# Loading the first chunk of condition weights ahead of the latent weights, and splitting the latent weights later on VectorE

## The diff under test

The load of the latent weights moves behind the first chunk of condition weights in the queue, so that the four x tiles and that chunk go ahead of it. On VectorE the wait for the latent weights, their cast and the first half of their split move behind the second hidden layer's sums and the first chunk's modulation; the second half of the split follows at once.

```diff
-            sp.dma_start(w_lat_raw, T["w_lat"]).then_inc(wlat_in, 16)
             for t in range(4):
                 x_first(t)
             for i in range(4):
+                if i == 1:
+                    sp.dma_start(w_lat_raw, T["w_lat"]).then_inc(wlat_in, 16)
                 for r in range(2):
                     sp.dma_start(wm[i][r], T["w_mod"][i, :, 4 * r:4 * r + 4, :]).then_inc(wm_in[i], 16)
...
             for t in range(4):
                 normalise(t)
+            hidden_sums(1)
+            modulation(0)
             dve.wait_ge(wlat_in, 16)
             link(nc.vector.tensor_copy(w_lat[0], w_lat_raw))
-            hidden_sums(1)
             latent_weights_lo(0)
-            modulation(0)
             latent_weights_lo(1)
             for e in range(2):
                 layer_input(e)
```

## What the kernel has to compute

```python
def rmsnorm(x, g):
    y = xf * lax.rsqrt(jnp.mean(xf * xf, axis=-1, keepdims=True) + EPS)
    return (y * g.astype(jnp.float32)).astype(x.dtype)

def ada_params(cond, w_mod, b_mod):
    mod = jax.nn.silu(cond) @ w_mod + b_mod
    shift, scale, gate = jnp.split(mod[:, None, :], 3, axis=-1)
...
    h = jnp.sin(z @ w1.astype(f32) + b1.astype(f32))      # Hyena filters
    h = jnp.sin(h @ w2.astype(f32) + b2.astype(f32))
...
    hp = rmsnorm(xp, norm_g[i]) * (1.0 + sc_p) + sh_p
    hs = rmsnorm(xs, norm_g[i]) * (1.0 + sc_s) + sh_s
...
    proj = h @ w_in
    u_a, g_a, cq, ckv, krope, g_b = jnp.split(proj, SPLIT_E, axis=-1)
```

## Baseline

| what | value |
|---|---|
| time, median of 3 runs | 1331.81 us (1331.32 to 1332.24) |
| the profiled execution | 1333.06 us, its span 1331.1 us |
| TensorE busy | 1267.6 us, 95% of the span |
| VectorE, ScalarE, GpSimd busy | 771.7, 407.0, 218.0 us |
| VectorE's first modulation starts | 30.46 us, after 2.18 us idle that TensorE ended |
| VectorE's second modulation starts | 36.91 us, after 2.09 us idle that TensorE ended |
| the latent weights' load | 2176 KB, 9.0 us from issue to landing |

### Its profile

The page is one execution under the profiler, slowest core; times in us unless marked ns, Lnnn a source line. Parts: engine busy times, 40 slices in busy tenths (PEclk is TensorE's granted clock), DMA queues, the critical chain, the costliest instruction groups (busy, mean ns, idle before and its releaser), DMA issues.

```text
span 1331.1 us, 16854 instructions
## 1 busy us (share of the span) xinstructions
PE 1267.6 (95%) x6322; PEld 1004.8 (75%) x6322; DVE 771.7 (58%) x1133; ACT 407.0 (31%) x711; POOL 218.0 (16%) x163
## 2 busy tenths in 40 slices
PE   5997999999998989799999999999999999999997
PEld 2897999999963456565555555578899999999886
DVE  5532747474763697867777878854423333334653
ACT  2643211212132113244444434545441111112321
POOL 1113000000034000044454455500000000000000
PEclk9998999999999989899999999999999999999999
DMA  8321343434250021500000000132121101113411
GB/s 359 139 88 68 114 148 121 148 115 146 97 202 12 32 102 42 180 7 7 1 30 0 24 0 18 34 114 81 64 94 34 34 33 33 33 34 127 189 48 64
DMA packets 33182, 106.99 MB, mean 80 GB/s; under 512 B 4043, under 2 KB 8335, under 8 KB 31216
## 3 DMA queue, kind: packets, MB, share of 16 engines
q1 hardware_dynamic: 31408, 99.30, 21.1%
q10 hardware_dynamic: 1728, 7.08, 1.4%
HBM read 89.66 MB, written 16.66 MB: 80 GB/s over the span
## 4 chain that ended last, share of the span: by engine, by line
PE 56%; DVE 9%; issue 3%; ACT 1%; DMA 0%; DVEq 0%; POOLq 0%; SPq 0%; POOL 0%; ACTq 0%
PE bank L573 21%; PE bank L1057 14%; PE bank L926 6%; PE bank L951 4%; PE bank L819 2%; DVE amax_part L1926 2%; PE bank L1129 2%; PE bank L907 2%; DVE amax_part L1928 1%; PE bank L885 1%; PE bank L962 1%; DVE SCR L1959 1%; PE bank L1139 1%; PE bank L836 1%; PE bank L1050 1%
## 5 line engine op out<-in xcount | busy, mean ns | idle before, releaser
L573 PE MATMUL bank<-H_r,WR_r 128*128 128x384 f32 x1728 | 352.1, 336 | 1.4 <-DVE H_r L2104 1.2
L573 PEld LDWEIGHTS bank<-H_r,WR_r 128*128 128x128 f32 x1728 | 303.0, 188 | 3.0 <-DVE H_r L2104 1.5
L573 PE MATMUL bank<-H_r,SCR_r 128*128 128x384 f32 x480 | 161.0, 335 | 0.0
L2259 POOL TENSOR_TENSOR fw<-fw,SCR 128x1024 f32<-128x1024 f32 x54 | 131.3, 2431 | 65.4 <-ACT SCR L1495 64.7
L1495 ACT ACTIVATE SCR<-bank 128x512 f32<-128x512 f32 x144 | 83.4, 598 | 108.2 <-PE bank L926 80.5
L573 PE MATMUL bank<-H_r,WX_r 128*128 128x384 f32 x384 | 99.3, 339 | 6.9 <-ACT SCR L1388 3.7
L2186 POOL TENSOR_SCALAR ssq<-ssq 128x1 f32<-128x1 f32 (+1 forms) x31 | 7.7, 247 | 542.4 <-ACT bank L1188 453.2
L573 PEld LDWEIGHTS bank<-H_r,SCR_r 128*128 128x128 f32 x480 | 90.5, 189 | 0.0
L1057 PE MATMUL bank<-KV_r 128*128 128x512 f32 x256 | 80.9, 392 | 0.0
L951 PE MATMUL bank<-SCR 128*64 128x512 f32 x288 | 78.7, 616 | 0.0
L573 PEld LDWEIGHTS bank<-H_r,WX_r 128*128 128x128 f32 x384 | 69.8, 190 | 8.4 <-ACT SCR L1388 4.6
(11 more groups left out here) (330 smaller groups left out, 2170.9 us busy)
## 6 DMA issues: line engine op xcount, KB each, us to landing
LATS<-w_mod_in SPq DMA_DIRECT2D x32, 512.0 KB, 3.4
SCR<-w_in_in SPq DMA_DIRECT2D x20, 512.0 KB, 3.5
SCR<-x_sample_in SPq DMA_DIRECT2D x16, 512.0 KB, 7.7
H<-w_mod_in SPq DMA_DIRECT2D x8, 1024.0 KB, 20.2
WR<-w_io_in SPq DMA_DIRECT2D x16, 512.0 KB, 3.4
sp_rows<-SCR SPq DMA_DIRECT2D x9, 512.0 KB, 2.6
KV<-sp_rows SPq DMA_DIRECT2D x9, 512.0 KB, 7.6
H<-w_oe_in SPq DMA_DIRECT2D x2, 2048.0 KB, 14.0
```

The lines of the kernel that those rows point to most:

```text
L573: last = nc.tensor.matmul(out, l, r, start=(n == 0), stop=(n == len(pairs) - 1))
L2259: ptt(p_acc, pT[0] if kt == 1 else p_acc, pT[kt % 3], ALU.add).then_inc(p_added, 1)
```

## A guess before measuring

TensorE was taken as the bound from the first latent matmuls on; these start 0.9 us later, the 2.05 us gain outweighed by 4.85 us of VectorE work after slack: 1331.81 + 0.9 = 1332.7 us, range 1331.0 to 1334.6.

## Timing with the edit

Run time stayed within half a per cent, up by 0.24%.

The changed kernel took 1334.53 us (1332.62 to 1336.39) against 1331.32 us (1329.65 to 1332.87) for the kernel before, timed beside it: 3.2 us more, ratio 1.0024, 95% interval 1.0017 to 1.0032. The profiled execution took 1334.89 us, its span is 1333.0 us, 1.9 us above that of before. Busy times hardly moved (TensorE 1268.7 us, VectorE 771.8 us), so the difference is one of order and clock. A ratio with its interval is taken over all executions of both kernels; it need not be the quotient of the two medians.

A forecast was written before the change was run, and what follows sets the result against it.

The forecast's parts named there:

- The gain from the earlier x: Kernel start: x lands some 5 us sooner, so the sine, second hidden layer and first modulation start 2.05 us earlier.
- VectorE's reduction: Before the first sine: the sine waits for this VectorE work, done at 16.92 us; the squares end near 14.
- The loss on VectorE: Before the first two layer inputs: cast (2.42) and first split (2.43) delay the second input from 34.82 to 37.62 us.
- TensorE's slack: Before the first latent matmuls: the old slack of 1.9 us is used up by the later second layer input.
- a gap near 2.8 us: On TensorE before the first latent matmuls: the wait for the second layer input, which might let the clock fall.
- The net wait of 0.9 us: First latent matmuls start near 37.66 instead of 36.73 us, 0.9 us later; nothing afterwards wins this back.
- the chance that the gap lets TensorE's clock fall: At the gap before the latent matmuls: 2 or 3 us more, above the sum; no separate chance given.
- The strongest way to the other side: Latent matmuls find their input earlier, cast and split hidden in a wait: 2.05 us stays, 1329.8 us; faster by over 0.2%: 0.07.

## Afterwards

### Why the prediction was right in its direction and short in its size

The main cause of the measured 3.2 us is the order on VectorE. Moved alone, with the loads left as before, it made the kernel 5.6 us slower (1337.13 against 1331.51 us, ratio 1.0040, 1.0027 to 1.0053). The load moved alone made it 2.1 us faster (1329.43 us, ratio 0.9986, 0.9977 to 0.9995). Together they come to 3.5 us.

The prediction was 0.9 us more, 1332.7 us, with a range of 1331.0 to 1334.6. The measured 1334.53 us lies at the very end of that range, and inside it by luck: the kernel before came out 0.5 us lower when it was timed again beside the change (1331.32 us) than the 1331.81 us that the sum started from, and 3.2 us on top of that would be 1335.0. A time within 0.2% had been given 0.79 and a slower one 0.14; with a ratio of 1.0024, 1.0017 to 1.0032, the less likely of the two was measured, though not clear of the border.

- **The gain from the earlier x was sized right.** The prediction said that x would land so early that the sine waits only for VectorE's reduction and starts 2.05 us sooner. It started at 16.95 instead of 19.00 us, and the load moved alone brought 2.1 us (0.7 to 3.1 by its interval).
- **The loss on VectorE was found, at the right place.** The prediction said that cast and first split, 4.85 us together, leave VectorE's idle time and stand between the first modulation and the layer inputs, that this eats up TensorE's slack, and that a gap near 2.8 us opens before the first latent matmuls. The gap was 2.87 us, and VectorE's second layer input ended it.
- **The net wait of 0.9 us holds only for like clocks.** The sum let the pair start at 37.66 us; it started at 36.36. The sum took TensorE's times from an execution of before in which the first chunk's products and the transposes behind them took 3.64 and 1.83 us; in the changed kernel they took 3.04 and 1.09 us, 1.3 us less for the same matmuls. That the clock had risen earlier is read from these durations alone, as the granted clock reads 1.00 there in both. In the second profiled execution of the change the two took 3.64 and 1.09 us and the pair started at 36.96 us; with the 1.83 us it would be 37.70 (an estimate from these rows).
- **The step that failed is the clock, which the prediction kept out of the sum.** It named the chance that the gap lets TensorE's clock fall, for 2 or 3 us more, but only as the upper end of its range. In each of three profiled executions with the gap (two of the change, one of the order alone) the granted clock fell to about half, 1.2 GHz, and the first latent pair took 5.5 to 5.7 us instead of 3.2. A size of 2.3 us belonged in the sum, which put it at nothing: 0.9 for the wait and 2.3 for the clock make 3.2 us, as measured (2.3 to 4.3 us by the interval). That the two come out so exactly is in part luck, since both sizes are read from single executions.
- **That the clock and not the loads slowed the pair is shown.** With dummy matmuls in the gap the clock stayed at 1.00, and the pair took 3.2 us beside 413 GB/s of loads, against 5.5 us beside 409 GB/s without them.
- **What stays open is how much of the median is the clock's.** Filling the gap moved the ratio from 1.0024 to 1.0019 with the whole change and from 1.0040 to 1.0029 with VectorE's order alone, some 0.7 and 1.5 us. Both go the right way, but the intervals overlap, and both are less than the 2.3 and 2.6 us by which the filled kernels' chunk behind the pair began earlier (40.42 against 42.70 us in the execution with a first chunk of 3.64 us too, and 41.86 against 44.44). In both filled executions the clock stayed low longer at the first projection (0.54 and 0.55 over 15 us, against 0.66 in the five others), which gave 1.3 to 1.5 us back. That this happens in most filled executions is not shown. Later waits moved single executions by as much: in the filled one a load of the next layer's weights, landing late at 971 us, cost 1.5 us.

The strongest way to the other side, that the whole gain stays and the kernel gets 2 us faster, was what happened with the load moved alone: it needed cast and split to stay ahead of the first modulation.

### What to carry to other kernels

Work that fills an idle stretch of an engine is free only there: before it is moved behind a wait, look at what the engine does next and who waits for it. Here the reordering of the loads was worth 2.1 us and the reordering of VectorE's work, made beside it, cost 5.6; the two should be tried apart. When a sum ends with a new gap of some 3 us on TensorE, take the slower clock behind it into the sum and not only into the range. When the clock is mended at one place, look at the next place where it falls before counting the gain.

### What the runs showed of the hardware

A gap of 2.87 us on TensorE, after some 15 us of matmuls (the last 0.95 us of them eight records of two columns each), was enough for the granted clock to fall from 2.4 to 1.2 GHz, already within the gap (granted clock 0.72, 0.88 and 0.83 over the gap in the three executions), and the latent pair behind it ran almost wholly at the lower level (0.53, 0.50 and 0.50). The 0.3 us waits left by the dummy matmuls did not do it. With the gap filled, the granted clock around the first projection, 75 us later, was 0.54 and 0.55 over 15 us, against 0.66 in the five executions without a fill.

By the durations, where the clock first rises differs between executions of nearly the same start (the granted clock reads 1.00 there in all of them): the first condition chunk, 16 matmul records, took 3.64, 3.04 and 2.88 us in the kernel before, the changed one and the one with the load moved alone, and 3.64 us again in the second execution of the changed kernel, while a later chunk wholly at the higher level took 1.92 us.

The Trainium skill says on its page "TensorE: Matmul & The Clock Gate", in Part 1, that the hardware's watch on TensorE runs free and does not start anew with a kernel, so that the point of transition varies. The traces agree that the point varies: the two executions of the changed kernel, 3.04 and 3.64 us, had the same instructions. Why it varies, no run here shows.
